# Keys and queries split on the way out of PSUM, modulation pieces of 512 columns with twelve in a place of their own, two activation buffers

## The chip, the cores and the metric

The program runs on all 8 cores of one Trainium2 chip. Each core computes 256 of the 2048 prompt tokens and one of the 8 sample tokens; there is no traffic between cores. The metric is the device time of the slowest core in microseconds (us). The kernel before takes 843.38 us (median of 3 runs, 838.48 to 843.79).

## The reference

One decoder layer in float32, D = 1024, 4 attention heads, 512 channels of a recurrence (RG-LRU), cut to what matters here:

```
mod = silu(c) @ w_ada + b_ada                  # 1024 -> 6 x 1024: shift, scale, gate, twice
h = rmsnorm(x) * (1 + scale) + shift
q, k, v, xr, gr = split(h @ w_in)              # 512 columns each
s = q[h, c] . k[h, c] / 8 - slope[h] * dist    # two components c per head, causal
o = (softmax(s[c=0]) - lam * softmax(s[c=1])) @ v ; o = rmsnorm(o) * g
u = conv4(xr); a, b from sigmoid(u @ wa), sigmoid(u @ wx); y = scan(a, b) * gelu(gr)
x = x + gate * rmsnorm([o, y] @ w_out)
h = rmsnorm(x) * (1 + scale_f) + shift_f
x = x + gate_f * rmsnorm((silu(h @ w_gate) * (h @ w_up)) @ w_ffn_out)
# returned too: k and v of the prompt, the states, and one token of each sample against a paged cache
```

## The kernel before

**Split products.** TensorE rounds its operands, so each float32 operand is kept as a high part (rounded copy) and a low part (what is left), and a product of h and a weight is three passes: high by high, high by low, low by high. ScalarE (ACT) writes the high parts, VectorE (DVE) or GpSimd (POOL) subtracts for the low ones.

**Stages.** `projection`, `attention`, `channel_mixing`, with a barrier between them; in each, one program per engine, in order, held together by semaphores.

**Projection.** Each core makes the keys, values and xr of all 2048 positions itself, in eight groups g of 256 tokens; the last group is the core's own and has two more columns for the sample token (258). A group's TensorE work is a list of tiles: x0 to x3, k0 to k3, v0, v1; the last has g0 to g3 and q0 to q3 between k and v, and s, the sample's value row, at its end. A tile is 24 matmuls (L403) into one of three PSUM banks, and ACT's `evac` takes it out: x at L509, k at L516, v at L524.

**Norm.** For group g: POOL squares and sums x (L314 to L323), PE sums over partitions (L356, in the tile list behind k2 of group 0, behind k0 of group 1, behind x2 of the others), ACT takes the root (L483), DVE divides (L695, L696), ACT applies the modulation (L487) and rounds h (L500), DVE makes the low part (L711). x has one buffer; SP's `load_x(g)` (L249) waits until h of group g - 1 is split.

**The raw ring.** Weights come through four slots of 512 KB: the table `RAW` (L52) gives the order. Four modulation pieces (w_ada), w_in piece 0, twelve more modulation pieces, w_in 1 to 11; then six quads of modulation pieces, one in each of groups 0 to 5 (`QUAD_IN`, L62), and eight pieces of w_in for gate and query. `round_w` (L462, ACT) and `split_w` (L670 DVE, L298 POOL) free a slot, or for modulation the matmuls that read it (L97, eight of 128 columns a piece, spread over four 32-column tiles; four pieces are a quad). `modulation_turn` (L105) turns the row into columns.

**ACT's and DVE's opening.** ACT: SiLU of c, rows of quad 0, round_w(0), the exponentials of lambda (L568 on), the root for group 0, then modulation and rounding of the first and the second half of h, with the row copies (L476) between.

**Keys and queries.** Keys leave PSUM as float32 and are stored to DRAM `kz` tile by tile on ACT's queue (L530); in the last group q stays in `sb_q`. ACT stores the sample's query and key as rows, q_row and k_row (L648, L650), 4 bytes an element. For attention, `load_k` (L123) brings a head's keys back, as high and low half by partition, into the ring's four slots, `round_k` (L144, ACT) writes the stationary place k_st and `low_k` (L151, DVE or POOL) its low half; `load_q` (L113), `round_q` (L130), `low_q` (L136) do that for queries. In the projection's tail ACT does round_k(0) behind q1 and round_k(1) behind v0, ahead of the eviction of v1. k_st has two places, which in the projection hold the high weights.

**Attention.** Eight steps s (4 heads by 2 query tiles of 128). A step: 16 score matmuls of 512 (L1017) in two PSUM places of 1024, read by DVE's `reduce` (L1190), which adds the distance `dist` and keeps the maximum; exponentials on ACT (L1119); DVE's `combine` (L1198 to L1207); turns on PE (L1028), copies on ACT; after the second query tile of a head the weighing with the values (L1040, 16 matmuls). The sample's attention runs on POOL. SP's loads stand in an order written out by hand. Then channel mixing starts with w_o.

Of the kernel before, what the change touches and what calls it, by code (L numbers as in the profile page):

```python
# [11 lines left out]
ALU = mybir.AluOpType  # L12
# [39 lines left out]
RAW = [("ada", i) for i in range(QUAD)] + [("w", 0)]  # L52
RAW += [("ada", i) for i in range(QUAD, ADA_FIRST)] + [("w", i) for i in range(1, NW)]
# [8 lines left out]
QUAD_IN = {g: ADA_FIRST // QUAD + g for g in range((ADA_LAST - ADA_FIRST) // QUAD)}  # L62
# [4 lines left out]
for _g in range(NG):  # L67
    TILES += [(_g, "x", i) for i in range(LT)] + [(_g, "k", i) for i in range(NH)]
    if _g == LASTG:
        TILES += [(_g, "g", i) for i in range(LT)] + [(_g, "q", i) for i in range(NH)]  # L70
    TILES += [(_g, "v", i) for i in range(OWN // P)]
    if _g == LASTG:
        TILES += [(_g, "s", 0)]
TILE_AT = {x: n for n, x in enumerate(TILES)}
# [3 lines left out]


K_STORES = 16 * (NH * NG // 2 + NH // 2)  # L80
# [11 lines left out]
def modulation_piece(pe, c4, to, c, piece):  # L92
# [16 lines left out]
def load_q(e, mods, h):  # L109

    for c in range(2):
        for part in range(2):
            e.dma_start(mods["qraw"][DH * part:DH * (part + 1), c, :], mods["q"][DH * c:DH * (c + 1), h, 0:OWN]  # L113
                        ).then_inc(mods["q_in"], 16)


def load_k(e, mods, io, h, *halves):

    for c in halves:
        if h:  # L120
            e.wait_ge(mods["k_split"], 2 * (h - 1) + c + 1)
        for part in range(2):
            e.dma_start(mods["kraw"][DH * part:DH * (part + 1), c, :], io["kz"][h, DH * c:DH * (c + 1), :]  # L123
                        ).then_inc(mods["k_in"][c], 16)


def round_q(act, mods, h, to):

    act.wait_ge(mods["q_in"], 16 * 4 * (h + 1))
    act.activation(to[:], mods["qraw"], ACT.Copy, scale=SCALE / SLOPE[h]).then_inc(mods["q_rounded"], 1)  # L130


def low_q(dve, mods, h, hi, lo):

    dve.wait_ge(mods["q_rounded"], h + 1)
    dve.scalar_tensor_tensor(out=lo[:], in0=mods["qraw"], scalar=SCALE / SLOPE[h], in1=hi[:].bitcast(F32),  # L136
                             op0=ALU.mult, op1=ALU.subtract).then_inc(mods["q_split"], 1)


def round_k(act, mods, h, *halves):  # L140

    for c in halves:
        act.wait_ge(mods["k_in"][c], 16 * 2 * (h + 1))
        act.activation(mods["k_st"][h % 2][:, c, :], mods["kraw"][:, c, :], ACT.Copy).then_inc(mods["k_rounded"], 1)  # L144


def low_k(e, mods, h, *halves):
    for c in halves:
        e.wait_ge(mods["k_rounded"], 2 * h + c + 1)
        k_st, kraw = mods["k_st"][h % 2], mods["kraw"]  # L150
        e.tensor_tensor(k_st[DH:P, c, :], kraw[DH:P, c, :], k_st[DH:P, c, :].bitcast(F32), ALU.subtract  # L151
                        ).then_inc(mods["k_split"], 1)


def projection(nc, mods, io):

    with ExitStack() as ctx:  # L157
# [17 lines left out]
        kout, vout = mods["kout"], buf("vout", [P, 2, NH * P])  # L175
# [23 lines left out]
        raw_in = [sem(f"raw_in{i}") for i in range(RR)]  # L199
        c_in, ident_in, k_in, x_in = sem("c_in"), sem("ident_in"), sem("consts_in"), sem("x_in")  # L200
# [6 lines left out]
        tile_done, evacuated = sem("tile_done"), sem("evacuated")  # L207
        conved, headed, gate_mm, gate_read, log_a, q_ready, rooted_a, scanned = (
            sem(n) for n in ("conved", "headed", "gate_mm", "gate_read", "log_a", "q_ready", "rooted_a", "scanned"))
        k_out, v_out, row_out, done_out = mods["k_out"], mods["v_out"], mods["row_out"], mods["done_out"]  # L210
        q_raw_in, d_in, k_rounded, k_split = (mods[n] for n in ("q_in", "d_in", "k_rounded", "k_split"))
        h0_rounded, h0_split, mod_dve = sem("h0_rounded"), sem("h0_split"), sem("mod_dve")
        sample_turned = sem("sample_turned")
# [17 lines left out]
        def _(sy):  # L231
# [14 lines left out]
            def load_x(g):  # L246

                sy.wait_ge(h_split, g)
                sy.dma_start(x[:, :, 0:OWN], io["xT"][:, :, g * OWN:(g + 1) * OWN]).then_inc(x_in, 16)  # L249
                if g == LASTG:  # L250
                    sy.dma_start(x[:, :, OWN:W9], io["xs"]).then_inc(x_in, 16)
            load(0)
            sy.dma_start(x[:, :, 0:OWN], io["xT"][:, :, 0:OWN]).then_inc(x_in, 16)
            for n in range(1, ADA_FIRST + NW):
                load(n)
                if n == RAW_AT["w", 4]:
                    load_x(1)
            for g in range(LASTG):
# [3 lines left out]
                if g + 2 < NG:  # L262
                    load_x(g + 2)
# [5 lines left out]
            sy.dma_start(mods["dist"][0], io["dist"][:, 0, :]).then_inc(d_in, 16)  # L269
            for i in range(2):  # L270
                sy.wait_ge(k_out[i], K_STORES)
            wait_split(sy, NW + 2 * LT - 1)
            load_k(sy, mods, io, 0, 0, 1)
            sy.wait_ge(evacuated, TILE_AT[LASTG, "q", 0] + 1)
            load_q(sy, mods, 0)
# [7 lines left out]
            load_k(sy, mods, io, 1, 0, 1)  # L283
# [5 lines left out]
        def _(pool):  # L289
# [36 lines left out]
            for i in range(1, 4):  # L326
                split_w(i)
            for g in range(1, NG):
                sum_squares(g)
            for i in range(NW, NW + LT):  # L330
                split_w(i)

        @block.tensor
        def _(pe):
            def modulation_quad(n):

                if n >= 2:
# [33 lines left out]
            def tile(n, part=None):  # L371
# [11 lines left out]
                for k in range(KT) if part is None else range(4 * part, 4 * part + 4):  # L383
# [3 lines left out]
                    if kind == "v":  # L387
                        pairs = [(a[:, k, i * P:(i + 1) * P], b) for a, b in (
                            (hh, w_hi(2 * LT + k // 2)[:, v]), (hh, w_lo[:, 2 * LT + k // 2, v]),
                            (hl, w_hi(2 * LT + k // 2)[:, v]))]  # L390
                        o = to[:, :]
                    elif kind == "s":
                        pairs = [(a[:, k, OWN:W9], b) for a, b in (
                            (hh, w_hi(2 * LT + k // 2)[:, v]), (hh, w_lo[:, 2 * LT + k // 2, v]),
                            (hl, w_hi(2 * LT + k // 2)[:, v]))]
                        o = to[0:SCOL, :]
                    else:
                        W, s, ks = width(g), SLOT[kind] + i, slice(k * P, (k + 1) * P)
                        pairs = [(w_hi(s)[:, ks], hh[:, k, 0:W]), (w_hi(s)[:, ks], hl[:, k, 0:W]),
                                 (w_lo[:, s, ks], hh[:, k, 0:W])]  # L400
# [1437 lines left out]
```

## Time and profile before

| | |
|---|---|
| median of 3 runs | 843.4 us (838.5 to 843.8) |
| the profiled execution (core 5, the slowest) | span 838.5 us |
| spans of the 8 cores in it | 823.7 to 838.5 us, granted clock 0.932 to 0.963 |
| PE, matmuls | 722.9 us busy, 86% |
| DVE / ACT / POOL | 399.5 (48%) / 402.0 (48%) / 325.6 (39%) |
| DMA | 114.45 MB, 136 GB/s over the span |
| projection's last matmul to the first score | 443.2 to 458.0 us |
| end of attention | 575.2 us |

Times in the rows count from the span's start. PE is busy most of the time, so the stretches where it is idle or runs at a low granted clock are what to look at; ACT, DVE and POOL have half of their time free, and matter only where PE waits for one of them. Matmul ends are modelled, so busy times of PE are rough.

### The profile page before, as it was taken

What the parts mean: (1) busy time and instruction counts of PE and PEld (TensorE: products, weight loads), DVE (VectorE), ACT (ScalarE), POOL (GpSimd) and SP (SyncE); (2) the same over time, 40 slices, a digit from 0 to 9 for tenths busy, and PEclk for the clock granted to TensorE, in tenths of its full rate; (3) what the DMA queues carried; (4) which work ended last, traced back from release to release, by engine and by line L of the source; (5) the groups of instructions that cost most, each with busy time, mean ns of one, the idle gap of its engine ahead of it and who ended that gap; (6) DMA issues with size and microseconds to landing.
All of it is one profiled execution on the core that took longest, in us unless ns stands there. A gap on an engine that the chain in (4) does not pass through costs nothing. (4 is left out here: it accounts for less than half of the span.)

```text
span 838.5 us, 13102 instructions; the slowest of 8 cores (823.7 to 838.5 us)
## 1 busy us (share of the span) xinstructions
PE 722.9 (86%) x5449; PEld 661.8 (79%) x5449; DVE 399.5 (48%) x530; ACT 402.0 (48%) x656; POOL 325.6 (39%) x175
## 2 busy tenths in 40 slices
PE   1678897969999999998993678799949999999994
PEld 0368797868989898988981456688949999999994
DVE  0435666381828191929470799963471222220003
ACT  0253553625655555563742655555663444444421
POOL 1235012142121304004001485323555888887842
PEclk9999998989999999999996898898988999999998
DMA  7856350505050505015668966064953556655301
GB/s 207 255 170 204 133 171 30 170 14 182 20 183 20 182 27 176 26 39 136 166 63 118 228 160 160 3 200 159 313 231 93 182 178 183 180 167 159 118 2 50
DMA packets 55725, 114.45 MB, mean 136 GB/s; under 512 B 9201, under 2 KB 32497, under 8 KB 54386
## 3 DMA queue, kind: packets, MB, share of 16 engines
q1 hardware_dynamic: 44898, 101.80, 42.3%
q10 hardware_dynamic: 10128, 9.72, 4.0%
q0 software_dynamic: 640, 2.10, 0.8%
q8 instruction: 43, 0.70, 0.4%
q14 instruction: 16, 0.13, 0.1%
HBM read 102.03 MB, written 10.52 MB: 134 GB/s over the span
## 5 line engine op out<-in xcount | busy, mean ns | idle before, releaser
L1421 PE MATMUL c_tile<-sb_h_hi,sb_w_hi 128*128 128x258 f32 x416 | 121.3, 291 | 8.0 <-DVE sb_h_lo L1655 7.5
L1421 PE MATMUL c_tile<-sb_h_lo,sb_w_hi 128*128 128x258 f32 x416 | 119.1, 286 | 0.0
L314 POOL TENSOR_TENSOR a_sq<-sb_x 128x1024 f32<-128x1024 f32 (+1 forms) x16 | 31.5, 1971 | 220.8 <-DMA sb_x<-xT 189.5
L1354 POOL TENSOR_TENSOR sb_w_o_lo<-sb_raw,sb_w_hi 128x1024 fp32r<-128x1024 f32 (+1 forms) x34 | 80.7, 2383 | 33.3 <-ACT sb_w_hi L1514 33.2
L403 PE MATMUL a_proj<-a_h_hi,sb_w_hi 128*128 128x256 f32 (+1 forms) x320 | 93.3, 292 | 0.0
L403 PE MATMUL a_proj<-a_h_hi,a_w_lo 128*128 128x256 f32 (+1 forms) x320 | 91.7, 287 | 0.0
L403 PE MATMUL a_proj<-a_h_lo,sb_w_hi 128*128 128x256 f32 (+1 forms) x320 | 91.7, 286 | 0.0
L1354 POOL TENSOR_TENSOR c_w_lo<-c_raw,sb_w_hi 128x1024 fp32r<-128x1024 f32 (+1 forms) x33 | 78.5, 2394 | 24.6 <-ACT sb_w_hi L1514 24.6
L1421 PEld LDWEIGHTS c_tile<-sb_h_hi,sb_w_hi 128*128 128x128 f32 x416 | 79.9, 192 | 9.5 <-DVE sb_h_lo L1655 7.6
L403 PE MATMUL a_proj<-sb_h_hi,sb_w_hi 128*128 128x256 f32 x256 | 77.4, 302 | 8.5 <-DVE sb_h_lo L780 3.8
L1421 PEld LDWEIGHTS c_tile<-sb_h_lo,sb_w_hi 128*128 128x128 f32 x416 | 80.4, 193 | 0.2
L403 PE MATMUL a_proj<-sb_h_hi,a_w_lo 128*128 128x256 f32 x256 | 76.1, 297 | 0.0
L403 PE MATMUL a_proj<-sb_h_lo,sb_w_hi 128*128 128x256 f32 x256 | 75.7, 296 | 0.0
L1421 PE MATMUL c_tile<-sb_h_hi,sb_w_o_lo 128*128 128x258 f32 x224 | 64.4, 287 | 0.0
L403 PEld LDWEIGHTS a_proj<-a_h_lo,sb_w_hi 128*128 128x128 f32 x320 | 62.3, 195 | 0.4
L403 PEld LDWEIGHTS a_proj<-a_h_hi,sb_w_hi 128*128 128x128 f32 x320 | 62.0, 194 | 0.7 <-ACT a_gr L518 0.2
L403 PEld LDWEIGHTS a_proj<-a_h_hi,a_w_lo 128*128 128x128 f32 x320 | 62.1, 194 | 0.0
L403 PEld LDWEIGHTS a_proj<-sb_h_hi,sb_w_hi 128*128 128x128 f32 x256 | 52.5, 205 | 9.6 <-DVE sb_h_lo L780 4.1
L151 POOL TENSOR_TENSOR sb_w_hi<-sb_raw,sb_w_hi 64x2048 fp32r<-64x2048 f32 x6 | 27.6, 4617 | 83.4 <-POOLq L157 66.4
L1675 DVE TENSOR_TENSOR c_ft<-c_sg,c_tile 128x258 f32<-128x258 f32 x22 | 9.3, 424 | 98.8 <-PE c_tile L1421 98.8
L1421 PE MATMUL c_tile<-sb_h_hi,c_w_lo 128*128 128x258 f32 x192 | 54.2, 282 | 0.0
L403 PEld LDWEIGHTS a_proj<-sb_h_lo,sb_w_hi 128*128 128x128 f32 x256 | 52.6, 206 | 0.3
(273 smaller groups left out, 1933.4 us busy)
## 6 DMA issues: line engine op xcount, KB each, us to landing
sb_raw<-w_ada SPq DMA_DIRECT2D x40, 512.0 KB, 9.5
sb_raw<-w_in SPq DMA_DIRECT2D x20, 512.0 KB, 7.7
sb_x<-xT SPq DMA_DIRECT2D x9, 1024.0 KB, 10.5
sb_raw<-kz SPq DMA_DIRECT2D x16, 512.0 KB, 9.2
sb_raw<-w_gate SPq DMA_DIRECT2D x12, 512.0 KB, 4.0
sb_raw<-w_up SPq DMA_DIRECT2D x12, 512.0 KB, 4.3
c_raw<-w_gate SPq DMA_DIRECT2D x10, 512.0 KB, 4.0
c_raw<-w_up SPq DMA_DIRECT2D x10, 512.0 KB, 4.8
```

What stands on the lines that cost most here:

```text
L151: e.tensor_tensor(k_st[DH:P, c, :], kraw[DH:P, c, :], k_st[DH:P, c, :].bitcast(F32), ALU.subtract).then_inc(mods["k_split"], 1)
L314: link(pool.tensor_tensor(sq[:, :, 0:W], xh, xh, ALU.mult))
L403: mm = pe.matmul(o, a, b, start=k == t == 0, stop=k == KT - 1 and t == 2)
L1354: return e.tensor_tensor(w_lo(n)[:, 0:size(n)], raw(n), w_hi(n)[:, 0:size(n)].bitcast(F32), ALU.subtract)
L1421: mm = pe.matmul(to[:, 0:W9], a[:, f], b[:, k, :], start=first and k == ks[0] and t == 0, stop=last and k == ks[-1] and t == 2)
L1675: dve.tensor_tensor(ft[:, f % 2, :], sg[:, f % 2, :], B[t % CB][:, 0:W9], ALU.mult).then_inc(gated, 1)
```

## The change

1. **Modulation pieces.** A piece is laid out as two k-tiles by 512 columns instead of eight by 128: two matmuls of 512 columns in place of eight of 128 (L94 after), on the same four 32-column tiles. Pieces 4 to 15 get a place of their own, `a_ada_early`, and are issued without a wait. The ring carries pieces 0 to 3, then w_in 0 to 11. That place is shared with most of the low weights, so split_w(i) for i < 12 waits for the modulation matmul of piece 4 + i. The six later quads move from groups 0 to 5 to groups 1 to 6.
2. **x** has two buffers; x0, x1 and x2 are issued in the opening, x(g + 3) in group g.
3. **Keys.** `evac` writes a key tile twice, raw and rounded; POOL makes the low part of group g - 1 behind the sums of group g, in the place of q. kz is (2, heads, 128, 2048), high and low; one store of the high part behind k3 and one of the low part behind v0 (behind g0 in the last group). k_own is one store.
4. **Queries.** Two evictions each (raw, and scaled and rounded); four subtractions on DVE behind the last scan.
5. **Loads for attention.** `load_q` is eight DMAs from SBUF to SBUF, `load_k` four DMAs straight into k_st; round_k, low_k, round_q, low_q in attention are gone. w_o goes to the ring early.
6. **Tail.** Order in the last group: ..., q, s, v0, v1; the turns of the sample's value row stand behind v0. PSUM banks are given out in another order so that the scores need none that v1 holds. POOL waits for all outputs before its gathers.

```diff
-RAW = [("ada", i) for i in range(QUAD)] + [("w", 0)]
-RAW += [("ada", i) for i in range(QUAD, ADA_FIRST)] + [("w", i) for i in range(1, NW)]
+RAW = [("ada", i) for i in range(QUAD)] + [("w", i) for i in range(NW)]
-QUAD_IN = {g: ADA_FIRST // QUAD + g for g in range((ADA_LAST - ADA_FIRST) // QUAD)}
+QUAD_IN = {g + 1: ADA_FIRST // QUAD + g for g in range((ADA_LAST - ADA_FIRST) // QUAD)}
...
-    piece = piece.rearrange("p (k f) -> p k f", k=KT)
+    piece = piece.rearrange("p (k f) -> p k f", k=2)
     for half in range(2):
-        for j in range(4):
-            mm = pe.matmul(to[32 * j:32 * j + 32, c * P:(c + 1) * P], c4[:, 4 * half + j, :],
-                           piece[:, 4 * half + j, :], start=half == 0, stop=half == 1)
+        k = 2 * i + half
+        j = k % QUAD
+        mm = pe.matmul(to[32 * j:32 * j + 32, :], c4[:, k, :], piece[:, half, :], start=k < QUAD, stop=k >= QUAD)
...
+def load_k(e, mods, io, h):
     for c in range(2):
+        for t in range(2):
+            e.dma_start(mods["k_st"][h % 2][DH * t:DH * (t + 1), c, :].bitcast(F32), io["kz"][t, h, DH * c:DH * (c + 1), :]
+                        ).then_inc(mods["k_in"][h], 16)
...
             def load_x(g):
-                sy.wait_ge(h_split, g)
+                if g >= 2:
+                    sy.wait_ge(h_split, g - 1)
...
             def split_w(i):
                 pool.wait_ge(w_rounded, i + 1)
+                if i < NW:
+                    pool.wait_ge(ada_used, QUAD + i + 1)
...
             for g in range(1, NG):
                 sum_squares(g)
+                low_k(g - 1)
...
-                    ins = act.activation(kout[:, i % 2, 0:W], src[:, 0:W], ACT.Copy)
+                    act.activation(kout[:, i, 0:W], src[:, 0:W], ACT.Copy)
+                    ins = act.activation(k_hi[:, i, 0:W], src[:, 0:W], ACT.Copy)
...
             for h in range(2, NH):
-                load_v(h)
-
-            sy.wait_ge(k_split, 2 * NH)
-            for n in range(RR):
-                sy.dma_start(mods["raw"][:, n, :], io["w_o"][n]).then_inc(mods["c_raw_in"][n], 16)
+                sy.wait_ge(scored, 4 * QT * (h - 1))
+                load_q(sy, mods, h)
+                load_k(sy, mods, io, h)
+                load_v(h)
```

SP's opening, first before and then after the change (sb_raw is the ring, a_ada_early the new place, sb_x and a_x the activations):

```order
L243 DMA sb_raw<-w_ada 128x1024
L253 DMA sb_x<-xT 128x8x256
L243 DMA sb_raw<-w_ada 128x1024 x3
L243 DMA sb_raw<-w_in 128x1024
L243 DMA sb_raw<-w_ada 128x1024 x12
L243 DMA sb_raw<-w_in 128x1024 x4
L249 DMA sb_x<-xT 128x8x256
```

Before, piece 0 of w_in is the fifth piece; after:

```order
L218 DMA sb_raw<-w_ada 128x1024 x4
L226 DMA a_x<-xT 128x8x256
L233 DMA a_ada_early<-w_ada 128x1024 x12
L218 DMA sb_raw<-w_in 128x1024 x5
L226 DMA sb_x<-xT 128x8x256
L218 DMA sb_raw<-w_in 128x1024 x7
L226 DMA a_x<-xT 128x8x256
L226 DMA sb_x<-xT 128x8x256
```

It stands behind all sixteen early modulation pieces, and no load ahead of it waits for a slot.

SP in attention, from the second block of dist on, before (kz are the stored keys, vz the values, sb_q the queries):

```order
L928 DMA b_dist<-dist 128x2048
L113 DMA sb_kout<-sb_q 64x256 x4
L123 DMA sb_raw<-kz 64x2048 x2
L926 DMA b_v<-vz 128x16x128
L123 DMA sb_raw<-kz 64x2048 x2
L939 DMA b_qb<-q_row 128x512
L940 DMA b_kp<-k_row 128x512
L941 DMA b_sb<-sample_bias 128x40
L113 DMA sb_kout<-sb_q 64x256 x4
L926 DMA b_v<-vz 128x16x128
L123 DMA sb_raw<-kz 64x2048 x4
```

and after:

```order
L941 DMA b_dist<-dist 128x2048
L939 DMA b_v<-vz 128x16x128
L948 DMA b_qb<-q_row 128x512
L949 DMA b_kp<-k_row 128x512
L950 DMA b_sb<-sample_bias 128x40
L939 DMA b_v<-vz 128x16x128
L953 DMA sb_raw<-w_o 128x1024 x4
L110 DMA sb_w_lo_q<-sb_h_hi 64x256 x4
L110 DMA sb_w_lo_q<-sb_h_lo 64x256 x4
L118 DMA sb_w_hi<-kz 64x2048 x4
L939 DMA b_v<-vz 128x16x128
```

The keys of head 2 were the third load; they now stand behind both values, w_o and eight query loads, and wait for the scores of head 0 to be done with their place. Those of head 3 follow the last row shown, which waits for the weighing of head 0.

## Rows read from the trace of the kernel before

**Rows 1.** Timeline of DVE: start us, us, operation, [idle before, releaser].

```profile
37.43 2.29 DVE L696 TENSOR_TENSOR sb_x<-sb_x,a_rstd 128x2048 f32<-128x2048 f32 x1
...
56.38 2.01 DVE L780 TENSOR_TENSOR sb_h_lo<-sb_x,sb_h_hi 128x1024 fp32r<-128x1024 f32 x1 [1.28 <-ACT sb_h_hi L592]
...
482.77 1.23 DVE L1190 CUSTOM_DVE_ANT_0 sb_s_last<-b_score,sb_x 128x1024 f32<-128x1024 f32 x1 [4.91 <-PE b_score L1017]
...
491.30 5.83 DVE L136 SCALAR_TENSOR_TENSOR sb_h_lo<-sb_kout,sb_h_hi 128x512 fp32r<-128x512 f32 x1
...
527.88 6.75 DVE L1203 SCALAR_TENSOR_TENSOR b_s<-b_s,b_ratio 128x1024 f32<-128x1024 f32 x2
...
542.11 2.48 DVE L1203 SCALAR_TENSOR_TENSOR sb_s_last<-sb_s_last,b_ratio 128x1024 f32<-128x1024 f32 x2
```

**Rows 2.** Timeline of PE, in the same columns.

```profile
45.64 3.64 PE L97 MATMUL a_gate<-sb_raw,a_c 128*32 128x128 f32 x64
...
131.02 1.22 PE L356 MATMUL a_norm<-a_ssum,sb_ones 128*128 128x256 f32 x2 [5.21 <-POOL a_ssum L323]
...
176.55 1.22 PE L356 MATMUL a_norm<-a_ssum,sb_ones 128*128 128x256 f32 x2 [7.82 <-POOL a_ssum L323]
...
456.60 0.58 PE L451 MATMUL a_norm<-sb_ident,a_rows 2*128 2x2 f32 x4 [13.43 <-ACT a_rows L526]
458.02 0.77 PE L1017 MATMUL b_score<-sb_w_hi,sb_h_hi 128*128 128x512 f32 x1 [0.84 <-PEq L157]
...
492.54 3.62 PE L1040 MATMUL b_o<-b_p_t,b_v 128*128 128x256 f32 x16
```

**Rows 3.** Windows: stretch, length, busy PE, PEld, DVE, ACT, POOL, granted clock, DMA share, GB/s.

```profile
2.50:17.50 15.00, 1.08 (x16) 0.66 (x16) 0.35 (x2) 0.22 (x1) 0.00 (x0) 1.00 0.95 244
20.00:45.00 25.00, 16.82 (x188) 11.22 (x184) 11.56 (x31) 7.58 (x13) 6.05 (x6) 1.00 0.86 255
52.00:54.00 2.00, 2.00 (x10) 2.00 (x10) 1.93 (x4) 1.17 (x2) 1.47 (x1) 1.00 1.00 363
131.00:136.00 5.00, 4.98 (x21) 4.80 (x22) 4.89 (x13) 0.47 (x1) 0.00 (x0) 0.50 0.00 0
425.00:430.00 5.00, 5.00 (x29) 4.33 (x28) 4.93 (x4) 1.71 (x3) 0.00 (x0) 1.00 1.00 27
460.00:480.00 20.00, 13.29 (x50) 8.95 (x49) 16.00 (x26) 11.56 (x12) 9.07 (x3) 0.84 1.03 227
```

**Rows 4.** Timeline of ACT.

```profile
23.54 1.05 ACT L462 ACTIVATE sb_w_hi<-sb_raw 128x1024 fp32r<-128x1024 f32 x1
30.50 0.20 ACT L568 ACTIVATE a_lsum<-a_lsum 128x2 f32<-128x2 f32 x1 [5.92 <-DVE a_sp L790]
...
43.69 2.06 ACT L487 ACTIVATE sb_x<-sb_x,sb_mod,sb_mul_m 128x256 f32<-128x256 f32 x4
...
49.34 0.60 ACT L476 ACTIVATE a_rows<-a_gate 128x512 f32<-128x512 f32 x1 [2.51 <-PE a_gate L97]
...
114.44 0.48 ACT L509 ACTIVATE a_xr<-a_proj,sb_valid 128x256 f32<-128x256 f32 x1 [0.58 <-PE a_proj L403]
...
336.38 0.48 ACT L509 ACTIVATE a_xr<-a_proj,sb_valid 128x256 f32<-128x256 f32 x1 [0.60 <-PE a_proj L403]
...
374.38 0.48 ACT L509 ACTIVATE a_xr<-a_proj,sb_valid 128x258 f32<-128x258 f32 x1 [0.62 <-PE a_proj L403]
...
446.39 1.91 ACT L144 ACTIVATE sb_w_hi<-sb_raw 128x2048 fp32r<-128x2048 f32 x1 [10.89 <-DMA sb_raw<-kz]
```

**Rows 5.** Timeline of POOL.

```profile
25.00 0.64 POOL L322 TENSOR_TENSOR a_sq<-a_sq 128x256 f32<-128x256 f32 x1
...
523.28 9.07 POOL L151 TENSOR_TENSOR sb_w_hi<-sb_raw,sb_w_hi 64x2048 fp32r<-64x2048 f32 x2 [6.00 <-ACT sb_w_hi L144]
```

**Rows 6.** DMA issues of the page: operation, count, KB each, us from issue to landing.

```profile
b_v<-vz SPq DMA_DIRECT2D x4, 1024.0 KB, 6.6
```

**Rows 7.** Timeline of SP's issuing: start us, us for the four together.

```profile
475.07 2.35 SPq L113 DMA_DIRECT2D sb_kout<-sb_q  x4
```

More of the change, by code:

```diff
@@ L70 @@
         TILES += [(_g, "g", i) for i in range(LT)] + [(_g, "q", i) for i in range(NH)]
-    TILES += [(_g, "v", i) for i in range(OWN // P)]
     if _g == LASTG:
         TILES += [(_g, "s", 0)]
+    TILES += [(_g, "v", i) for i in range(OWN // P)]
 TILE_AT = {x: n for n, x in enumerate(TILES)}
@@ L109, in load_q @@
 def load_q(e, mods, h):
-    for c in range(2):
[L112 to L152, printed above, removed]
+    for t in range(2):
+        for c in range(2):
+            for part in range(2):
+                e.dma_start(mods["q_st"][h % 2][DH * part:DH * (part + 1), t, c, :].bitcast(F32),
+                            mods["q_own"][t][DH * c:DH * (c + 1), h, :].bitcast(F32)).then_inc(mods["q_in"][h], 16)
+def load_k(e, mods, io, h):
+    for c in range(2):
+        for t in range(2):
+            e.dma_start(mods["k_st"][h % 2][DH * t:DH * (t + 1), c, :].bitcast(F32), io["kz"][t, h, DH * c:DH * (c + 1), :]
+                        ).then_inc(mods["k_in"][h], 16)
 def projection(nc, mods, io):
@@ L257, in _ @@
                     load_x(1)
+            load_x(2)
             for g in range(LASTG):
@@ L268, in _ @@
             sy.wait_ge(h_split, NG)
[L269 to L275, printed above, removed]
+            sy.dma_start(mods["dist"][0], io["dist"][:, 0, :]).then_inc(d_in[0], 16)
+            sy.wait_ge(k_hi_out, 16 * NG)
+            sy.wait_ge(k_lo_out, 16 * NG)
+            sy.wait_ge(tile_done, TILE_AT[LASTG, "g", LT - 1] + 1)
+            load_k(sy, mods, io, 0)
             sy.dma_start(io["conv_kept"], io["state_conv"]).then_inc(done_out, 16)
@@ L282, in _ @@
             sy.dma_start(io["h_sample"], hsamp[:]).then_inc(done_out, 16)
-            load_k(sy, mods, io, 1, 0, 1)
+            for h in range(2):
+                sy.wait_ge(q_split, h + 1)
+                load_q(sy, mods, h)
+            sy.wait_ge(tile_done, TILE_AT[LASTG, "q", NH - 1] + 1)
+            load_k(sy, mods, io, 1)
             sy.wait_ge(evacuated, len(TILES))
@@ L327, in _, with low_k @@
                 split_w(i)
+            def low_k(g):
+                W = width(g)
+                if g:
+                    pool.wait_ge(k_lo_out, 16 * g)
+                for i in range(NH):
+                    pool.wait_ge(evacuated, TILE_AT[g, "k", i] + 1)
+                    pool.tensor_tensor(k_lo[:, i, 0:W], kout[:, i, 0:W], k_hi[:, i, 0:W].bitcast(F32), ALU.subtract
+                                       ).then_inc(k_split, 1)
             for g in range(1, NG):
                 sum_squares(g)
+                low_k(g - 1)
             for i in range(NW, NW + LT):
                 split_w(i)
+            low_k(LASTG)
         @block.tensor
@@ L440, in _ @@
                         tile(n)
+                    if g == LASTG and (kind, i) == ("v", 0):
+                        pe.wait_ge(evacuated, TILE_AT[g, "s", 0] + 1)
+                        pe.wait_ge(rooted, NG)
+                        for h in range(NH):
+                            mm = pe.transpose(nps[:, SCOL * h:SCOL * (h + 1)], v_row[:, h * P:(h + 1) * P],
+                                              mods["ident"][0:SCOL, 0:SCOL])
+                        mm.then_inc(sample_turned, 1)
                     if (kind, i) == norm_at(g) and g < LASTG:
@@ L841, in _ @@
             scan(LASTG)
+            for h in range(NH):
+                dve.wait_ge(evacuated, TILE_AT[LASTG, "q", h] + 1)
+                dve.scalar_tensor_tensor(out=mods["q_own"][1][:, h, :], in0=q_sb[:, h, 0:OWN], scalar=SCALE / SLOPE[h],
+                                         in1=mods["q_own"][0][:, h, :].bitcast(F32), op0=ALU.mult, op1=ALU.subtract
+                                         ).then_inc(q_split, 1)
             dve.wait_ge(col_read, ADA_LAST // QUAD)
@@ L1761 @@
 }
-SCRATCH = {"kz": (NH, P, SEQ), "vz": (SEQ // P, P, NH * P), "q_row": (NH, P), "k_row": (NH, P)}
+SCRATCH = {"kz": (2, NH, P, SEQ), "vz": (SEQ // P, P, NH * P), "q_row": (NH, P), "k_row": (NH, P)}
 def program(nc, io):
```

228 lines of the change are left out of this document (109 added, 119 removed).

## The prediction, made before the changed kernel ran

> **What bounds the kernel now.** I read the timeline of TensorE (PE) first, for the places where it stands still, then the engine that released it, then the windows with the DMA rate. In the channel mixing behind 575 us the change has no instruction but a renumbered wait (its eight pieces of modulation take the new shape, off the path); so all is decided before 575 us. Three things cost time there. (a) The opening: modulation pieces pass through four slots, and h of group 0 is whole only at 58.4 us (56.38 and 2.01) [rows 1]. (b) Groups 1 and 2: PE waits 5.2 and 7.8 us for the norm's sums [rows 2], since x has one buffer and the next x is loaded only when h is split; after each wait it runs at a granted 0.50, that is 1.2 of its 2.4 GHz, up to 136 us the first time [rows 3]. (c) The hand-over and attention: PE is idle 13.4 us before 456.6 [rows 2], because ScalarE (ACT), in order, waits 10.9 us for the keys of head 1 before it evicts the last value tile [rows 4]; and in attention VectorE (DVE) is held up by key and query splitting.
>
> **The opening, step by step.** The twelve early pieces get a place of their own, so SP issues all without a wait; but w_in piece 0 now stands behind them. Ahead of it: 16 pieces and itself at 0.524 MB, x at 1.05 MB, about 0.8 MB of constants (estimate from their tensors' sizes): 10.8 MB. The trace moved 244 GB/s in 2.5 to 17.5 us and 255 at a DMA share of 0.86 later, so about 296 at full share [rows 3]: 3.7 MB by 17.5 us, 7.1 MB more in 24, landing near 42 (my estimates: at 255 GB/s 46, at the 363 that one window reached 37). Who waits: ACT has round_w(0) as its second work, and DVE split_w(0); behind them stand the exponentials, root(0), normalise(0) and all multipliers. Before, round_w(0) ran at 23.5 us. So a chain of short steps now starts at 42: rounding 1.05 and splitting about 1.8, lambda products 1.4 (estimate, seven small DVE steps), then from ACT 30.50 to the end of the normalisation at 39.7, 9.2; column turn and multiplier 0.4; the first half's modulation 2.1 (43.69) and rounding 1.1, 3.2; from the fourth row copy at 49.34 to the whole h at 58.4, 9.05 [rows 1, 4]. Sum 26.1, less 1 for overlap: h whole at 67 instead of 58.4, a loss of 8.7. Group 0 then needs 38.0 (the length of group 6, without modulation: 374.38 - 336.38) less 1.4 for half a tile done, plus 3 for cold matmuls. Group 1's first eviction comes at 67.1 + 39.6 + 2.9 = 109.6, before 114.44 [rows 4]: **gain 4.8**. The slots refill during it, since x of group 1 no longer stops SP until h is split.
>
> **Groups 1 to 7.** Two x buffers let x of group g come two groups early. Sums are ready before PE asks: 5.2 + 7.8 fall away, and half of the 5 us at half clock that the window shows behind the first and of 4 (estimate) behind the second: 13 + 4.5, **gain 17.5** [rows 2, 3]. The modulation quad of group 0 moves to group 6: 1.8 (64 passes in 3.64 us at the cold rate, half when warm [rows 2]) and about 1 for the turn, **loss 2.8**; the columns streamed, 8192, stay when 64 passes of 128 become 16 of 512. New work: 32 second evictions of at most 0.48 on ACT, which has that idle in every group; 32 subtractions k_lo on GpSimd (POOL), about 0.64 each [rows 4, 5]. They are hidden behind PE's 38 us a group, but in the last group they follow four weight splits and precede DVE's convolution: I charge **loss 1**; without the cover it were 2.6 a group.
>
> What that POOL work does to DVE is seen in attention: two combine instructions that take 2.48 us at 542 take 6.75 at 527.9, beside a 9.07 us pair of POOL subtractions [rows 1, 5]. The Trainium skill, SBUF — State Buffer, section Who interferes with whom, says that a DVE instruction with two SBUF inputs fully blocks behind a GpSimd one. By that rule the 32 new subtractions could hold DVE up to 20 us in all; by the rows DVE has the room, and the sum stays.
>
> **Hand-over.** ACT no longer rounds keys, so the last value tile is evicted as PE ends it. PE ended at 456.60 - 13.43 = 443.2. Plus 1 for the query evictions, 0.6 for the eviction, 1.4 to the first score as before: 446.2 against 458.02: **gain 11.8** [rows 2]. Three things may be late there: head 0's key load (issued when the last gate tile is done, about 416), its eight query loads, head 1's keys. Between 425 and 430 the DMA engines moved 27 GB/s at share 1.00 [rows 3], because of the stores of q_row and k_row, 1024 elements of 4 bytes. I take queries in by 440, keys of head 1 by 454.
>
> **Attention**, 117.2 us from first score to 575.2. Removed from DVE's line: the wait of 4.9 at 482.8 (ACT had been rounding keys), the query splits, 5.8 at 491.3 and two of about 0.6 (512 columns at the pace of 542.11), 4.3 of lock at 527.9 [rows 1]: 16. PE's own work is a floor: 3.6 of weighing a step [rows 2], 16 score passes and the turns, near 10 in all, so I take 13 (bounds 5 and 20). Added: (1) dist of the second block is queued behind head 1's keys and lands 12 us after first score where four reductions of 1.23 and their reads last 6, and 1 goes by before they begin: 5. (2) Head 2's keys may load only when head 0 is scored, straight into the stationary place, behind both value loads, w_o and eight query loads. From 446: 5.8 MB in small rows at 227 GB/s and 5.7 MB in long ones at 340, a little under the 363 of the best window [rows 3]: 42 us and 2 of latency, 490, needed about 486 (446 and four steps of 10: 542.11 less 527.88, less the lock): 4. (3) Head 3's keys are issued behind the value load that waits for weighed(0): eight query and four key issues at 0.59 are 7, which cover the value load's 6.6 [rows 6, 7], then the keys 8 and 2 of latency: 17 us, needed one step of 10 later: 7. Net 13 - 16: **loss 3**, with bounds of 10 gained and 12 lost.
>
> **Sum.** 4.8 + 17.5 - 2.8 - 1 + 11.8 - 3 = 27.3, plus 1 for fewer cold stretches: 28.3. Against the profiled execution's 838.5 that is 810.2; its time is the lowest of the three runs, so against their median of 843.4 it is **815**.
>
> **Rivals.**
> A, forecast: as summed, 815, own range 806 to 825.
> B, transfers are in time: keys of heads 2 and 3 and dist do not wait. For it: the DMA engines were idle at times even in attention. Against: share 1.03 at 227 GB/s from 460 to 480 [rows 3]. Then attention gains 13 instead of losing 3: 843.4 - 44 = 799.
> C, transfers are later still: w_in at 46 (4 lost), queries and keys of head 0 held by the small stores to 453 (7 lost), head 2 and 3 keys 3 more each: 843.4 - 11 = 832. For it: 27 GB/s in the very stretch where the query loads now are. Against: those loads are issued some us before the stores. The Trainium skill, DMA: Bandwidth & Descriptors, section Specifications, calls writes under 512 B read-modify-write; the row agrees in that the engines are busy and move little.
> D, slower: wide passes. Four 32-column tiles run side by side: 64 passes of 128 in 3.64 us are 57 ns each, while the weighing, not tiled, needs 3.62 / 16 = 0.226 us for 256 columns warm [rows 2], which is 0.226 for 128 cold. If 512-column passes do not overlap, a quad costs 7.2 instead of 1.8 warm, 5.4 more in six groups and about 18 in the opening, 50 in all: 843.4 - 28 + 50 = 865. It decides from 2.5 us more per quad on (15 + 13). For it: the row's overlap rests on many short passes in flight. Against: the same four tiles in the same order, and the same columns.
> E, nothing gained: the late w_in costs 20 instead of 8.7, and the hand-over is bound by SP's chain of loads: 843.4 - 28 + 11 + 12 = 838.
>
> **How the numbers follow.** A 0.50, B 0.20, C 0.15, D 0.05, E 0.10. Predicted 815. The range reaches to B's 799 less a little and to C's 832 plus a little: 797 to 835, leaving out D, most of E and the far side of B. Within 1% (835 to 852, about what a measurement of this kernel can tell from no change): E and the edge of C, 0.11. Slower by over 1%: D, 0.05. Faster: 0.84.
>
> **What will show it.** In the profile after: round_w(0) on ACT near 42 us and h of group 0 whole near 67; no wait for ssum in groups 1 and 2; a quad of 16 wide passes in under 2 us; the first score within 3 us of the last value tile; DVE combines at 2.5 us except beside POOL's sample product; PE waits ahead of score(4,0) and score(6,0) for keys, 4 and 7 us. The prediction is wrong if w_in lands before 35 or after 48 us, if those two key waits are absent or over 12 us each, or if PE waits for q or k at the first score.

## The result, and the profile after

The changed kernel is **slower**: 857.2 us (median of 4, 854.3 to 860.4) against 841.3 us before, ratio **1.0182**, 95% interval 1.0144 to 1.022. Forecast were 815 us; the range ended at 835. Most executions of some of the runs below had one die (four of the eight cores) at a lower clock; of those runs only profiles are read, or the median span of the cores of the quieter die, and no ratio is given.

Its page (the head and the busy times):

```profile
span 852.4 us, 11977 instructions; the slowest of 8 cores (840.1 to 852.4 us)
PE 713.7 (84%) x4873; PEld 637.1 (75%) x4873; DVE 386.6 (45%) x528; ACT 394.0 (46%) x680; POOL 327.7 (38%) x201
```

Every engine but POOL has less to do than before, and the span is 13.9 us longer: the time went into waits and into what they bring with them. PE's timeline, where it stands still (same columns as [rows 2]):

```profile
37.28 3.64 PE L94 MATMUL a_gate<-a_ada_early,a_c 128*32 128x512 f32 x16 [22.23 <-DMA a_ada_early<-w_ada]
76.55 0.58 PE L407 MATMUL a_proj<-sb_h_hi,sb_w_hi 128*128 128x256 f32 x1 [4.02 <-DVE sb_h_lo L795]
113.11 2.07 PE L372 MATMUL a_gate<-a_u,a_wg 128*128 128x256 f32 x4 [11.93 <-DVE a_u L739]
408.76 2.09 PE L372 MATMUL a_gate<-a_u,a_wg 128*128 128x258 f32 x4 [5.17 <-DVE a_u L746]
461.64 6.83 PE L1014 MATMUL b_score<-sb_w_hi,sb_w_lo_q 128*128 128x512 f32 x16 [6.54 <-DMA sb_w_lo_q<-sb_h_lo]
477.02 3.33 PE L1014 MATMUL b_score<-sb_w_hi,sb_w_lo_q 128*128 128x512 f32 x7 [5.75 <-DVE b_mx L1175]
511.11 3.75 PE L1014 MATMUL b_score<-sb_w_hi,sb_w_lo_q 128*128 128x512 f32 x8 [10.34 <-issue]
545.00 3.75 PE L1014 MATMUL b_score<-sb_w_hi,sb_w_lo_q 128*128 128x512 f32 x8 [12.07 <-issue]
588.81 1.99 PE L1434 MATMUL c_norm<-c_sq,sb_ones 128*32 128x258 f32 x8 [1.22 <-ACT c_sq L1507]
```

There is no wait for ssum in groups 1 and 2 any more, and the hand-over's 13.43 us [rows 2] are 6.54. But a wait of 11.93 us for the convolution (`a_u`) has come into group 0, and two of 10.34 and 12.07 us ahead of the scores of heads 2 and 3 (at which PE waits for keys; the view can name no releaser). ACT's timeline in the opening and at group starts, to be held against [rows 4]:

```profile
49.51 1.06 ACT L473 ACTIVATE sb_w_hi<-sb_raw 128x1024 fp32r<-128x1024 f32 x1 [35.63 <-DMA sb_raw<-w_in]
133.97 0.48 ACT L521 ACTIVATE a_xr<-a_proj,sb_valid 128x256 f32<-128x256 f32 x1 [0.60 <-PE a_proj L407]
383.43 0.48 ACT L521 ACTIVATE a_xr<-a_proj,sb_valid 128x258 f32<-128x258 f32 x1 [0.60 <-PE a_proj L407]
```

From these rows the two executions compare stage by stage. The ends of a stage are h of group 0 whole, the first eviction of group 1 and of group 7, PE's last projection matmul (461.64 - 6.54 = 455.1), the first score, and the first matmul of channel mixing's norm (576.11 before, 588.81 after).

| stage | before, us | after, us | difference | forecast |
|---|---|---|---|---|
| to h of group 0 whole | 58.4 | 76.5 | +18.1 | +8.7 |
| group 0 | 56.0 | 57.4 | +1.4 | -13.5 |
| groups 1 to 6 | 259.9 | 249.5 | -10.5 | -14.7 |
| group 7 | 68.8 | 71.7 | +2.9 | +1 |
| last matmul to first score | 14.8 | 6.5 | -8.3 | -11.8 |
| attention | 118.1 | 127.2 | +9.1 | +3 |
| rest | 262.4 | 263.6 | +1.2 | -1 |
| sum | 838.5 | 852.4 | +13.9 | -28.3 |

### The profile page after: what moved, and what is told of

Its sections match the earlier page's. It is cut to its first block and busy times, and to the rows that moved or that the text cites. A ratio compares the mean times of both kernels' runs of the same rounds, so it can differ in the third digit from the quotient of the medians.

```text
span 852.4 us, 11977 instructions; the slowest of 8 cores (840.1 to 852.4 us)
## 1 busy us (share of the span) xinstructions
PE 713.7 (84%) x4873; PEld 637.1 (75%) x4873; DVE 386.6 (45%) x528; ACT 394.0 (46%) x680; POOL 327.7 (38%) x201
## 5 line engine op out<-in xcount | busy, mean ns | idle before, releaser
L322 POOL TENSOR_TENSOR sb_q<-a_kout,a_k_hi 128x256 f32<-128x256 f32 (+1 forms) x32 | 33.0, 1039 | 190.4 <-ACT a_k_hi L529 190.4
L407 PE MATMUL a_proj<-sb_h_hi,sb_w_hi 128*128 128x256 f32 x256 | 75.1, 293 | 4.0 <-DVE sb_h_lo L795 4.0
L407 PE MATMUL a_proj<-sb_h_lo,sb_w_hi 128*128 128x256 f32 x256 | 73.7, 288 | 0.0
L1014 PE MATMUL b_score<-sb_w_hi,sb_w_lo_q 128*128 128x512 f32 x128 | 42.8, 483 | 36.1 <-issue 22.7
L407 PE MATMUL a_proj<-a_h_hi,a_w_lo 128*128 128x256 f32 (+1 forms) x240 | 67.7, 282 | 0.0
L1014 PEld LDWEIGHTS b_score<-sb_w_hi,sb_w_lo_q 128*128 128x128 f32 x128 | 28.0, 232 | 47.4 <-issue 41.9
L407 PE MATMUL a_proj<-sb_h_hi,a_w_lo 128*128 128x256 f32 x192 | 54.3, 283 | 0.0
L372 PE MATMUL a_gate<-a_u,a_wg 128*128 128x256 f32 (+1 forms) x128 | 36.3, 408 | 21.2 <-DVE a_u L739 11.9
L407 PEld LDWEIGHTS a_proj<-sb_h_hi,sb_w_hi 128*128 128x128 f32 x256 | 50.2, 196 | 4.6 <-DVE sb_h_lo L795 4.3
## 6 DMA issues: line engine op xcount, KB each, us to landing
sb_raw<-w_ada SPq DMA_DIRECT2D x28, 512.0 KB, 11.8
```

The lines of the kernel that those rows point to most:

```text
L322: pool.tensor_tensor(k_lo[:, i, 0:W], kout[:, i, 0:W], k_hi[:, i, 0:W].bitcast(F32), ALU.subtract).then_inc(k_split, 1)
L372: pe.matmul(gps[n % 2][:, 0:W], wg[:, LT * (i % 2) + i // 2, :], u[:, i // 2, 0:W], start=True, stop=True).then_inc(gate_mm, 1)
L407: mm = pe.matmul(o, a, b, start=k == t == 0, stop=k == KT - 1 and t == 2)
L1014: mm = pe.matmul(SB[r % 2][:, CUT * t:CUT * (t + 1)], q_st[h % 2][:, i, c, qt * P:(qt + 1) * P], k_st[h % 2][:, c, k0:k0 + CUT], start=i = ...
```

## The experiments

Two theories. **Q (order of transfers):** what the change moved behind other loads, or behind a waiting load, comes too late. **L (lock):** POOL's work, which the change put beside DVE's convolution, slows that convolution. Against both stands that the losses are elsewhere: in the chain of short steps, or in DMA engines with no room whatever the order. Each edit is made to the changed kernel, unless said otherwise, and all ratios are to the kernel before.

**w_in piece 0 issued early.**

```diff
             load_x(0)
+            load(RAW_AT["w", 0])
             for i in range(QUAD, ADA_FIRST):
...
-            for n in range(RAW_AT["w", 0], NW + QUAD):
+            for n in range(RAW_AT["w", 1], NW + QUAD):
```

> The changed kernel with one edit: piece 0 of w_in is issued right behind x of group 0, ahead of the twelve early modulation pieces. Theory Q (transfers issued together share the DMA engines, so what stands behind the twelve is late): round_w(0) at 20 to 28 us instead of 49.5, h of group 0 whole at 60 to 64 instead of 76.5, the time 8 to 14 us less than that of the change, ratio to before about 1.005. Rival P (the late h is set by the modulation pieces and their row and column turns, or by POOL's and DVE's work, not by w_in): round_w(0) early, but h whole still past 72 and the time within 3 us of the change, ratio 1.015 to 1.02.

Measured: 848.3 us, ratio **1.0055** (1.0026 to 1.0083). SP's timeline of the changed kernel, then of this one (start us, us for all):

```profile
3.37 0.72 SPq L226 DMA_DIRECT2D a_x<-xT  x1
4.13 29.55 SPq L233 DMA_DIRECT2D a_ada_early<-w_ada  x12
33.72 18.46 SPq L218 DMA_DIRECT2D sb_raw<-w_in  x5
```

```profile
8.95 0.33 SPq L218 DMA_DIRECT2D sb_raw<-w_in  x1
9.33 24.25 SPq L234 DMA_DIRECT2D a_ada_early<-w_ada  x12
```

The twelve issues take 29.55 us although none has a wait in front, so w_in piece 0 is not even issued until 33.7. Issued at 8.95, it is rounded by ACT at 29.6, and h of group 0 is whole at 66.4, ten us sooner; the other stages keep their waits (11.99 for u, 11.45 and 13.45 for keys).

Q holds for ten of the 18 us that the opening had lost. The other eight stay, and 66.4 is later than the 60 to 64 expected. DVE's timeline shows what holds h now: the split of piece 0.

```profile
40.60 1.23 DVE L686 TENSOR_TENSOR sb_w_lo_q<-sb_raw,sb_w_hi 128x1024 fp32r<-128x1024 f32 x1 [24.44 <-PE a_gate L94]
```

By the change, `split_w(0)` waits for the modulation matmul of piece 4, because the low weights share the place of the early pieces. ACT had rounded the piece by 30.6, but that matmul waits for its load until 38.56. So the second thing that makes h late is the shared place; no run takes this wait away.

**POOL's sums of group 2 behind the convolution of group 0.**

```diff
             for g in range(1, NG):
+                if g == 2:
+                    pool.wait_ge(headed, 1)
                 sum_squares(g)
                 low_k(g - 1)
```

> The changed kernel with one wait added: POOL begins the sums of group 2 only when DVE's convolution of group 0 is done. Theory L (the convolution is slow because DVE and POOL lock each other out of SBUF): twelve convolution instructions take about 5.1 us instead of 11.8, PE's wait for u falls from 11.9 to about 5, the time is 6 to 8 us less, ratio 1.010. Rival M (the wait is set by the start of the convolution behind the last weight split, and the slow pace is not POOL's doing): instructions stay near 1 us each, the wait stays over 10 us, ratio 1.018.

Measured: 853.3 us, ratio **1.0104** (1.0034 to 1.0174). DVE's timeline at the convolution: before the change, after it, and here.

```profile
88.08 1.38 DVE L721 TENSOR_SCALAR a_u<-a_xr,a_lv 128x256 f32<-128x256 f32 x4
89.49 5.09 DVE L724 SCALAR_TENSOR_TENSOR a_u<-a_xr,a_lv,a_u 128x256 f32<-128x256 f32 x12
```

```profile
98.55 2.65 DVE L736 TENSOR_SCALAR a_u<-a_xr,a_lv 128x256 f32<-128x256 f32 x4
101.23 11.83 DVE L739 SCALAR_TENSOR_TENSOR a_u<-a_xr,a_lv,a_u 128x256 f32<-128x256 f32 x12
```

```profile
98.32 2.65 DVE L738 TENSOR_SCALAR a_u<-a_xr,a_lv 128x256 f32<-128x256 f32 x4
101.01 5.60 DVE L741 SCALAR_TENSOR_TENSOR a_u<-a_xr,a_lv,a_u 128x256 f32<-128x256 f32 x12
```

The same twelve instructions take 5.09, 11.83 and 5.60 us. POOL in the changed kernel during them:

```profile
98.06 2.66 POOL L322 TENSOR_TENSOR sb_q<-a_kout,a_k_hi 128x256 f32<-128x256 f32 x3 [6.20 <-ACT a_k_hi L529]
...
102.66 2.07 POOL L301 TENSOR_TENSOR a_sq<-a_x 128x1024 f32<-128x1024 f32 x1
104.81 1.32 POOL L302 TENSOR_TENSOR a_sq<-a_sq 128x512 f32<-128x512 f32 x1
```

PE's wait for u is 5.25 instead of 11.93. The interval overlaps that of the changed kernel (1.0144 to 1.022), so the gain in time is read from this row more than from the ratio. L holds, and the partner is not so much the new key subtraction as the sums of group 2, which the second x buffer has brought forward to 102.7. The Trainium skill, SBUF — State Buffer, section Who interferes with whom, has a DVE instruction with two SBUF inputs contend with a GpSimd instruction that reads SBUF; the runs agree, 5.09 against 11.83 us. The same section lets tensor_scalar contend too, in its two-port mode; of that the four instructions above show 1.38 alone and 2.65 beside POOL.

**Keys and queries of head 3 ahead of value 2.**

```diff
                 load_k(sy, mods, io, h)
+            for h in range(2, NH):
                 load_v(h)
```

> The changed kernel with SP's order in attention changed: queries and keys of heads 2 and 3 first, then the values of heads 2 and 3. Theory Q (the keys of head 3 are late only because their issue stands behind the value load that waits for the weighing of head 0): PE's wait of 12.1 us ahead of the scores of head 3 falls below 2 us, the time is 9 to 12 us less, ratio about 1.005. Rival B (the DMA engines have no room, so that keys of head 3 and value 2 only change places): the wait moves to the weighing of head 2, the time changes by under 3 us.

Measured: 845.3 us, ratio **1.0038** (1.0004 to 1.0072): 1.4% given back by one moved load. SP in the changed kernel (from the load of value 0), then here (from the keys of head 2):

```profile
472.11 0.38 SPq L939 DMA_DIRECT2D b_v<-vz  x1
...
477.76 8.80 SPq L953 DMA_DIRECT2D sb_raw<-w_o  x4
...
492.46 2.55 SPq L118 DMA_DIRECT2D sb_w_hi<-kz  x4
523.15 0.38 SPq L939 DMA_DIRECT2D b_v<-vz  x1
523.58 5.62 SPq L110 DMA_DIRECT2D sb_w_lo_q<-sb_h_hi  x4
...
531.73 2.46 SPq L118 DMA_DIRECT2D sb_w_hi<-kz  x4
```

```profile
493.26 2.61 SPq L118 DMA_DIRECT2D sb_w_hi<-kz  x4
498.98 2.40 SPq L110 DMA_DIRECT2D sb_w_lo_q<-sb_h_hi  x4
...
503.97 2.51 SPq L118 DMA_DIRECT2D sb_w_hi<-kz  x4
525.59 19.90 SPq L939 DMA_DIRECT2D b_v<-vz  x2
```

In the changed kernel SP stands from 495 to 523 at the value load. It waits for the weighing of head 0, and the keys of head 3 stand behind that load. With the load moved there is no wait over 1.2 us ahead of head 3; that ahead of head 2 is 11.03, about as before (10.34). Q holds here.

The start of attention looks different in this profile, though the edit does not touch it. PE's waits at the first score and for the second block of dist are

```profile
454.09 2.08 PE L1015 MATMUL b_score<-sb_w_hi,sb_w_lo_q 128*128 128x512 f32 x8 [2.01 <-PEq L124]
...
478.67 6.70 PE L1015 MATMUL b_score<-sb_w_hi,sb_w_lo_q 128*128 128x512 f32 x16 [16.65 <-DVE b_mx L1176]
```

where the changed kernel had 6.54 and 5.75. These two waits vary from profile to profile.

**w_o behind the keys of head 2.**

```diff
-            for n in range(RR):
-                sy.dma_start(mods["raw"][:, n, :], io["w_o"][n]).then_inc(mods["c_raw_in"][n], 16)
             for h in range(2, NH):
...
                 load_k(sy, mods, io, h)
+                if h == 2:
+                    for n in range(RR):
+                        sy.dma_start(mods["raw"][:, n, :], io["w_o"][n]).then_inc(mods["c_raw_in"][n], 16)
```

> The changed kernel with one edit: the four loads of w_o are issued behind the keys of head 2 instead of ahead of its queries. Theory Q (2.1 MB ahead of them and 8.8 us of issuing hold the keys of head 2): their issue comes about 7 us earlier, PE's wait of 10.3 us ahead of the scores of head 2 falls to 2 to 5 us, the time 5 to 8 us less, ratio 1.010. Rival: the keys of head 2 wait for the place that head 0's scores leave, so they land as late as before; wait over 9 us, ratio 1.018.

Measured: 851.9 us, ratio **1.0105** (1.0047 to 1.0163). The interval overlaps that of the changed kernel, so here too the rows carry the reading. PE ahead of the scores of heads 2 and 3:

```profile
504.72 3.38 PE L1015 MATMUL b_score<-sb_w_hi,sb_w_lo_q 128*128 128x512 f32 x8 [4.94 <-issue]
...
539.45 3.58 PE L1015 MATMUL b_score<-sb_w_hi,sb_w_lo_q 128*128 128x512 f32 x8 [12.16 <-issue]
```

The keys of head 2 are issued at 488.3 instead of 492.5 (4 us earlier, where 7 were expected), and the wait is 4.94 us instead of 10.34. Q again. The wait ahead of head 3 stays at 12.16 against 12.07. So it does not come from the late keys of head 2: those delay the weighing of head 0 and the scores of head 3 alike.

**x one group ahead instead of two** (the load of x as before the change; the buffers stay).

> The changed kernel with x loaded as before the change, group g only when h of group g - 1 is split (two buffers stay). By the prediction, the two buffers are worth 13 us of waits and 4.5 of cold clock: PE waits for the sums again, 3 to 8 us in each of groups 1 and 2, and the time is 8 to 18 us more than that of the change, ratio 1.028 to 1.040. Rival: group 0 is bound by the convolution anyway, so that the wait in group 1 hides behind it and only group 2 pays: 5 to 8 us, ratio about 1.026.

Measured: ratio 1.0265 (1.0076 to 1.0455), a wide interval. PE's timeline:

```profile
111.92 2.07 PE L371 MATMUL a_gate<-a_u,a_wg 128*128 128x256 f32 x4 [5.76 <-DVE a_u L738]
147.61 0.70 PE L359 MATMUL a_norm<-a_ssum,sb_ones 128*128 128x256 f32 x2 [3.55 <-POOL a_ssum L309]
194.79 1.22 PE L359 MATMUL a_norm<-a_ssum,sb_ones 128*128 128x256 f32 x2 [6.65 <-POOL a_ssum L309]
```

Both waits for the sums are back, 10.2 us together, and the wait for u is 5.76 with nothing done to POOL. The early x buys the one and pays for part of it with the other. The ratio is the rival's (1.026), below the 1.028 to 1.040 that the prediction's price would give.

**The three repairs together** (w_in piece 0; POOL's wait; in attention queries and keys of heads 2 and 3, then value 2, w_o, value 3).

> The three edits once more (w_in piece 0 behind x of group 0; POOL's sums of group 2 behind the convolution of group 0; keys and queries of heads 2 and 3 ahead of value 2, w_o and value 3), for a ratio from undisturbed executions. Theory: the losses found one at a time add up, ratio 0.975 to 0.985, so the three repairs turn the loss of 1.8% into a gain. Rival: the next waits take half of it, 0.99 to 1.0.

Measured: 826.4 us against 838.7, ratio **0.9836** (0.9799 to 0.9872): faster than both kernels. From 1.0182 it gives back 0.035 of the 0.043 that the four single steps sum to; with the intervals as they are, that does not tell whether part is lost. The same kernel on two other chips took 818.2 us against 828.8 before the change, and 821.0 against 838.9 (median spans of the quieter die). Its rows:

```profile
68.95 0.58 PE L410 MATMUL a_proj<-sb_h_hi,sb_w_hi 128*128 128x256 f32 x1 [6.06 <-DVE sb_h_lo L798]
98.80 1.65 PE L375 MATMUL a_gate<-a_u,a_wg 128*128 128x256 f32 x3 [5.76 <-DVE a_u L742]
446.03 6.68 PE L1018 MATMUL b_score<-sb_w_hi,sb_w_lo_q 128*128 128x512 f32 x16 [6.36 <-DMA sb_w_lo_q<-sb_h_lo]
461.86 4.72 PE L1018 MATMUL b_score<-sb_w_hi,sb_w_lo_q 128*128 128x512 f32 x12 [6.19 <-DVE b_mx L1179]
491.74 3.75 PE L1018 MATMUL b_score<-sb_w_hi,sb_w_lo_q 128*128 128x512 f32 x8 [6.14 <-issue]
554.86 1.99 PE L1438 MATMUL c_norm<-c_sq,sb_ones 128*32 128x258 f32 x8 [1.22 <-ACT c_sq L1511]
```

Attention now takes 554.86 - 446.03 = 108.8 us: 9.3 less than before the change, 18.3 less than after it. What is left are the queries at the first score, the second block of dist, and the keys of head 2; and h of group 0, which is whole at 69.0 where it was at 58.4 before the change.

**The low keys of group 0 behind the convolution as well.**

> As the three edits, and POOL's four subtractions of low keys of group 0 wait for the convolution too. Theory L (DVE with two SBUF operands and POOL lock each other out, DVE with one operand is slowed as well): the four convolution instructions of one operand fall from 2.65 to about 1.4 us in sum, PE's wait for u by 1.2 us, the time by 1 to 2 us, ratio 0.001 to 0.002 lower, at the edge of what is measured. Rival: one operand is not slowed by POOL: 2.65 stays.

Measured: 824.0 us, ratio 0.9816 (0.9766 to 0.9865); the gain over the run above is not measurable. The row is clear:

```profile
88.54 1.38 DVE L741 TENSOR_SCALAR a_u<-a_xr,a_lv 128x256 f32<-128x256 f32 x4
89.96 5.09 DVE L744 SCALAR_TENSOR_TENSOR a_u<-a_xr,a_lv,a_u 128x256 f32<-128x256 f32 x12
```

The one-operand instructions are back at 1.38 us: POOL slowed these too.

**The small row stores.** Two runs on top of the three repairs, read by their profiles.

> The kernel of the three edits, and in addition the store of k_row (512 elements of 4 bytes) moves from behind the last query eviction to behind the last key eviction, some 40 us earlier. Theory S (the small stores hold the DMA engines ahead of the first scores): the waits of PE for queries and of DVE for the second block of dist, together 12 to 19 us so far, fall by about a half, 5 to 8 us less than the three edits alone. Rival O (what is late there is SP's issuing and the keys of head 1): under 2 us.

> The kernel of the three edits, and in addition both row stores move behind the eviction of the last value tile. Theory S: the queries of head 0 have landed when PE asks (no wait at the first score), but the second block of dist now shares the engines with the stores: that wait stays at 6 to 15 us; the time 2 to 6 us less than the three edits alone. Rival O: the wait at the first score stays over 4 us, the time the same or more.

PE's waits at the first score and for dist are 6.35 and 7.11 us with k_row early, 3.28 and 16.25 with both stores late; the three repairs alone, on the same chip, have 2.01 and 8.19, and 6.36 and 6.19 in the run above. With the stores in their place the changed kernel and its variants above had from 2.01 to 9.17 at the first score and from 5.75 to 16.65 for dist. All values of the two runs lie inside this spread, so they decide nothing between S and O. What sets the two waits stays open.

**Three that changed nothing.** By the same measure as above, the quieter die of one chip: the kernel before 838.9 us, the three repairs 821.0.

> The three edits, and the keys of head 1 are issued behind the second block of dist instead of ahead of it. Theory T (dist waits for what is ahead of it in the queue, 2.1 MB of keys): DVE's wait for dist ahead of the third score pass falls from about 8 us to under 3, the keys of head 1 land in time, the time 4 to 6 us less than the three edits alone. Rival S (the small row stores hold the engines until about 460 us whatever stands in the queue): the wait for dist stays over 5 us and the time within 2 us.

822.7 us. The wait for dist falls to 2.40, and a wait of 4.60 for the keys of head 1 appears behind it: in this profile the order chooses which of the two is late.

> The three edits, and SP issues w_in pieces 1 to 11 only when the sixteenth modulation piece has landed. Theory Q (what is in flight together shares the engines): the third and fourth quad land 2 to 4 us sooner, h of group 0 is whole at 60 to 62, but pieces 1 to 3 of w_in land later and hold the first tile: no gain, 0 to 3 us more than the three edits alone. Rival (h alone is what counts): 2 to 4 us less.

821.3 us, with h whole at 65.7 (65.3 with the three repairs), not the 60 to 62 of Q. The pieces of w_in issued behind the quads take nothing measurable from them.

> The kernel before with one setting of the change, 2048 bytes of scratch for dynamic DMA descriptors, and nothing else. Rival R (the change is slower because less room for descriptors makes SP block at each issue: the twelve early pieces took 29.6 us to issue): the time rises by 5 us or more, ratio over 1.006, and issues of 512 KB take over 2 us each. Theory Q (issuing blocks because the engines are full, at either size): ratio 1.000 within its interval.

840.0 us against 838.9, and twelve issues of 512 KB take 21.1 us where they took 21.6: in the kernel before the smaller scratch costs nothing. The changed kernel was not run with the larger one, so for its twelve issues in a row this is argued.

## Why the prediction was wrong

**Five terms of the sum failed.** By the table they miss 9.4, 14.9, 4.2, 6.1 and 3.5 us, 38 of the 42 between -28.3 and +13.9. Two of the prediction's own signs of being wrong came: w_in landed after 48 us, and PE waits for a query at the first score. The key waits, 10.3 and 12.1, stand at the edge of a third (over 12 each).

- **Opening, "landing near 42".** The step that failed is the landing of w_in piece 0: ACT rounds it at 49.5. The sum took it as landed once the 10.8 MB up to it had moved. The bytes were sized well (DMA share and GB/s are the last two columns):

```profile
0.00:42.00 42.00, 11.03 (x42) 2.61 (x42) 1.16 (x7) 2.10 (x3) 9.09 (x16) 0.72 0.90 268
42.00:49.50 7.50, 1.92 (x16) 0.50 (x16) 0.00 (x0) 0.00 (x0) 0.00 (x0) 0.90 0.34 127
```

  268 GB/s for 42 us are 11.3 MB. But SP could not issue piece 0 before 33.7, and from there it took 15.8 us to its rounding. Three further pieces of w_in were issued behind it by 38.3 and moved beside it, yet for the last 7.5 us the engines were busy only a third of the time; why the piece took so long stays open. The chain from there measured 27.0 us (49.5 to 76.5), 25.1 forecast. The first experiment confirms that the late piece holds the chain: with the piece early, the chain starts at 40.6. There the wait for the shared place takes over, which the prediction did not have.
- **Group 0, 38.0 - 1.4 + 3.** The largest miss, and the step that failed is a wait put at nothing: 11.93 us for the convolution, and 1.38 behind it. The cold stretches are two:

```profile
76.50:82.00 5.50, 5.45 (x25) 5.45 (x26) 0.98 (x1) 2.37 (x3) 5.36 (x3) 0.50 0.40 136
113.10:116.10 3.00, 2.98 (x7) 2.44 (x8) 2.97 (x3) 0.95 (x2) 0.00 (x0) 0.50 0.00 0
```

  8.5 us at a granted 0.50 lose 4.3, where 3 were taken. The stage ends with the first tile of group 1, 2.9 us, which the forecast had too: 38.0 + 2.9 - 1.4 + 11.9 + 1.4 + 4.3 is 57.1, measured 57.4. The prediction asked whether the slots refill in time and not when DVE can begin the convolution: it first splits eight pieces of w_in, until 98.6, and PE asks at 101.2. Of the wait, 6.7 us are the lock (second experiment) and 5.2 this late start. The prediction cited the rule of the lock, gave it 20 us, and set it aside with "by the rows DVE has the room". Room on average is no room at one place. It also weighed only the new subtractions, and not the sums that its own second x buffer brings forward.
- **Groups 1 to 6, 17.5 gained.** The waits fell away as said. With the moved quad 14.7 should be left, and 10.5 came, because group 1 (133.97 to 179.25) took 45.3 us where groups of 40.8 were counted on. PE waits 2.67 us there for ACT's eviction of a gate, until 162.69, and runs cold behind it:

```profile
165.00:167.00 2.00, 2.00 (x6) 1.54 (x5) 2.00 (x1) 0.53 (x2) 1.92 (x2) 0.50 0.00 0
```

  The quad was priced right: 2.8 more in group 6 (40.9 against 38.0), 3.64 us cold for its sixteen wide passes as for the 64 short ones [rows 2], so rival D was never near.
- **Attention, 4 and 7 for keys.** Right in kind and place, and dist too (5.7 for 5), but 10.3 and 12.1 in size. For head 2 the step is the issue: 492.5, after 8.8 us in which SP issued w_o (the fourth experiment). Ahead of that SP stands from 457.4 to 472.1 at the wait for the stores of the values, which the sum did not have and no run removes; before the change it issued its next loads at 458.3, right behind dist. For head 3 the step is the 17 us from the weighing to the landing: PE could begin at 545.0, 22 us after SP's 523.1. The value and the twelve loads behind it took 11.0 us to issue where 7 were allowed. The scores asked for the keys 9.8 us after the weighing, as forecast (10).
- **Hand-over, 11.8 gained, measured 8.3.** The eviction is in time as forecast. The queries land 3.5 us after the 3.0 that were allowed, in a stretch with the small stores:

```profile
444.00:460.00 16.00, 11.10 (x50) 8.50 (x48) 2.40 (x3) 2.91 (x5) 0.00 (x0) 0.92 0.98 42
```

  The engines have a share of 0.98 and move 42 GB/s. That the stores hold the queries is argued: the runs that moved them do not show it.

The rivals C and E named right mechanisms (later w_in, later keys) with too small prices, 832 and 838; both stop there because each kept the gains of the other parts. No rival put the late opening, the lock and the late keys together, and E, the nearest, got a chance of 0.10.

## What to carry to other kernels

A load without a wait still has a place in a queue: if a transfer is moved behind others, ask when the queue can issue it at all. A wait on one engine's progress in the middle of an in-order list of loads is only as good as that progress: put loads that are ready by another condition ahead of it. When two things share a place, the second one waits for the user of the first. When a buffer is added so that an engine can run ahead, look at what the work it brings forward now lies beside; here one GpSimd job moved forward cost PE 6.7 us on a path where DVE has more than half of its time free.

## What the runs showed that was not expected

SP's issuing is slow while the engines are busy: twelve issues of 512 KB without any wait took 29.55 us at a DMA share of 0.94, 2.5 us each, where the first four took 2.14 together. A piece was not in when the bytes ahead of it and its own had moved: 11.3 MB by 42.0 us against 10.8 counted up to it, and it was rounded at 49.5. Four one-operand DVE instructions reading 128x256 took 1.38 us alone and 2.65 beside POOL, where the prediction had suspected only two-operand ones.
